# Making the modulation vectors of a two-layer transformer later and in halves

**Profile.** The page is one execution under the profiler, slowest core; times in us unless marked ns, Lnnn a source line. Parts: engine busy times, 40 slices in busy tenths (PEclk is TensorE's granted clock), DMA queues, the critical chain, the costliest instruction groups (busy, mean ns, idle before and its releaser), DMA issues.

```text
span 2032.8 us, 34463 instructions
## 1 busy us (share of the span) xinstructions
PE 1953.1 (96%) x12636; PEld 1664.9 (82%) x12636; DVE 1057.8 (52%) x1966; ACT 891.4 (44%) x1513; POOL 1186.9 (58%) x904
## 2 busy tenths in 40 slices
PE   6999999999999999998999999899999999999997
PEld 3766676778888878887889999787899998879997
DVE  2169786626434322688647751885743038565402
ACT  3211444324333332434546654546554354555533
POOL 2333233343445455464586989565588876649895
PEclk8999999999999999999999999999999999999998
DMA  9899231234632333243444567433355564326563
GB/s 390 283 347 340 68 100 56 79 113 81 160 103 83 103 94 93 83 147 103 135 148 141 180 193 227 153 106 95 115 177 178 176 194 149 105 82 181 184 188 102
DMA packets 115688, 306.57 MB, mean 151 GB/s; under 512 B 29673, under 2 KB 44393, under 8 KB 115317
## 3 DMA queue, kind: packets, MB, share of 16 engines
q1 hardware_dynamic: 112664, 298.06, 45.4%
q10 hardware_dynamic: 2908, 6.90, 1.8%
HBM read 300.19 MB, written 8.06 MB: 152 GB/s over the span
## 4 chain that ended last, share of the span: by engine, by line
PE 39%; issue 34%; POOL 21%; DVE 4%; ACT 1%; POOLq 0%; ACTq 0%; DMA 0%; DVEq 0%
POOL w_lo L656 20%; PE bank L1173 11%; PE bank L1175 11%; PE bank L1174 11%; PE bank L1639 1%; PE bank L1640 1%; PE bank L1641 1%; DVE H L1892 1%; DVE rinv L1884 1%; PE bank L1818 1%; DVE u_lo L1892 1%; DVE nb L1884 0%; DVE v_lo L1892 0%; DVE up_g L1892 0%; ACT w_hi L697 0%
## 5 line engine op out<-in xcount | busy, mean ns | idle before, releaser
L656 POOL TENSOR_TENSOR w_lo<-raw,w_hi 128x512 fp32r<-128x512 f32 x884 | 1168.9, 1350 | 824.5 <-ACT w_hi L697 824.0
L697 ACT ACTIVATE w_hi<-raw 128x1024 fp32r<-128x1024 f32 x442 | 466.7, 1057 | 287.8 <-PE bank L1175 231.0
L1173 PE MATMUL bank<-h_hi,w_hi 128*128 128x256 f32 (+1 forms) x1280 | 433.5, 339 | 6.3 <-ACT V L706 2.4
L1175 PE MATMUL bank<-h_hi,w_lo 128*128 128x256 f32 (+1 forms) x1280 | 425.6, 333 | 0.0
L1174 PE MATMUL bank<-h_lo,w_hi 128*128 128x256 f32 (+1 forms) x1280 | 425.6, 332 | 0.0
L1173 PEld LDWEIGHTS bank<-h_hi,w_hi 128*128 128x128 f32 x1280 | 241.0, 188 | 53.8 <-issue 20.5
L1175 PEld LDWEIGHTS bank<-h_hi,w_lo 128*128 128x128 f32 x1280 | 241.1, 188 | 26.4
L1174 PEld LDWEIGHTS bank<-h_lo,w_hi 128*128 128x128 f32 x1280 | 241.2, 188 | 25.4 <-issue 0.2
L1173 PE MATMUL bank<-u_hi,w_hi 128*128 128x272 f32 (+1 forms) x736 | 213.7, 290 | 3.2 <-DVE u_lo L1892 3.2
L1174 PE MATMUL bank<-u_lo,w_hi 128*128 128x272 f32 (+1 forms) x736 | 211.3, 287 | 0.0
L1175 PE MATMUL bank<-u_hi,w_lo 128*128 128x272 f32 (+1 forms) x736 | 211.1, 287 | 0.0
(11 more groups left out here) (341 smaller groups left out, 3688.4 us busy)
## 6 DMA issues: line engine op xcount, KB each, us to landing
raw<-in_wstream SPq DMA_DIRECT2D x442, 512.0 KB, 3.6
ada_raw<-in_wada SPq DMA_DIRECT2D x96, 512.0 KB, 6.4
biash<-rpb_by_offset SPq DMA_DIRECT2D x64, 64.0 KB, 2.9
rpb_by_offset<-in_rpb SPq DMA_DIRECT2D x16, 224.0 KB
bias_by_distance<-vec ACTq DMA_DIRECT2D x1, 3264.0 KB
bias<-bias_by_distance SPq DMA_DIRECT2D x2, 1632.0 KB, 9.0
X<-in_x_in ACTq DMA_DIRECT2D x1, 2048.0 KB, 11.7
bias<-bias_by_distance SPq DMA_DIRECT2D x2, 864.0 KB, 6.1
```

Source lines behind the costliest of these rows:

```text
L656: i = pool.tensor_tensor(w_lo[:, s, part], raw[:, s, part], w_hi[:, s, part].bitcast(F32), ALU.subtract)
L697: act.activation(w_hi[:, s, :], raw[:, s, :], ACT.Copy).then_inc(sem("w_hi_ready"), 1)
L1173: pe.matmul(o, hi, a_hi, start=start, stop=False)
L1175: return pe.matmul(o, lo, a_hi, start=False, stop=stop)
```

**Starting point.**

| | before |
|---|---|
| median of three runs | 2035.17 us (2031.12 to 2044.36) |
| the profiled execution's own time, and its span | 2034.59 us, 2032.8 us |
| TensorE busy | 1953.1 us (96%) |
| VectorE busy | 1057.8 us (52%) |
| ScalarE busy | 891.4 us (44%) |
| GpSimd busy | 1186.9 us (58%) |
| DMA bytes | 306.57 MB |

**Computes.**

```python
for l in range(2):
    mod = (silu(c) @ w_ada[l] + b_ada[l])[:, None, :]
    sh1, sc1, g1, sh2, sc2, g2 = split(mod, 6, axis=-1)
    mod_c = silu(c_ctx) @ w_ada[l] + b_ada[l]            # w_ada[l]: 1024 x 6144, 24 MB
    csh1, csc1, cg1, csh2, csc2, cg2 = split(mod_c, 6, axis=-1)
    h = rmsnorm(x, norm1_g[l]) * (1 + sc1) + sh1
    hc = rmsnorm(xc, norm1_g[l]) * (1 + csc1) + csh1
    p = h @ w_in[l]                                       # GLU, q, k, v, gates
    ...                                                   # the same of hc, in layer 0 in full
    y_conv = conv_branch(p[..., :GLU_END], ...)           # depthwise convolution of 31 taps
    y_attn = merge_heads(neighbourhood_attention(q, k, v, k_c, v_c, na_rpb[l])) @ w_na_out[l]
    x = x + g1 * gated_merge(p[..., QKV_END:], y_conv, y_attn, w_out[l])
    h2 = rmsnorm(x, norm2_g[l]) * (1 + sc2) + sh2
    x = x + g2 * conv_ffn(h2, w_up[l], ffn_dw[l], ffn_dw_b[l], w_down[l])
```

**Change tried.** Layer 0's group 0 is made in two halves of the features, from a reordered stream: units 0 and 1 give shift and scale of features 0 to 511, units 2 and 3 those of the rest. x is loaded first, in two pieces on SyncE's queue, and the first norm's squares are summed on VectorE instead of by eight matmuls. The first four slabs take the first half's feature tiles, then the second half's. The 12 units of layer 1 leave layer 0's input projections; they are loaded again in pieces of 512 KB into memory that is free for a while, and made in four batches: shift and scale 1 ("mixed", in layer 0's second norm), gate 1 and shift 2 ("between", in layer 1's first norm), scale 2 ("merged", ahead of layer 1's output projection) and gate 2 ("mixed1", in layer 1's second norm). There they stand where filling matmuls stood. "Merged" and "mixed1" fill two of the array's four column groups.

```diff
+LATE = {"mixed": (3, range(ADA_PIECES), 7), "between": (4, range(ADA_PIECES), 5),
+        "merged": (5, range(0, ADA_PIECES, 2), 5), "mixed1": (5, range(1, ADA_PIECES, 2), 7)}
+LATE_EARLY = 5
...
+            def halved_chunks(i, tag):
...
+                a, b = range(4), range(4, DC)
+                block(a, (0, 1))
+                ada_half(2)
+                block(a, (2,))
+                ada_half(3)
+                block(a[0:2], (3,))
+                ada_half_turn(1)
+                block(a[2:4], (3,))
+                ada(ADA_GROUP)
+                block(b, (0, 1))
+                block(b, (2,))
+                block(b, (3,))
...
+            def late_pieces(batch, lo, hi):
+
+                g, pieces, b = LATE[batch]
+                if lo == 0:
+                    pe.wait_ge(sem(f"ada_late_{batch}"), 16 * len(pieces))
+                    pe.wait_ge(*after("cs_late", int(batch in ("merged", "mixed1"))))
+                    claim(b)
+                for n in range(lo, hi):
+                    k, half = divmod(pieces[n], 2)
+                    for j in range(2):
+                        q = 32 * (2 * half + j)
+                        mm = pe.matmul(bank[b][q:q + 32, :], cs_late[:, k, :], late_at[batch][n][:, 2 * j:2 * j + 2, :],
+                                       start=k == 0, stop=k == DC - 1, tile_position=(0, q))
+                    mm.then_inc(*done("ada_slab_read", ADA_PIECES * g + pieces[n]))
...
+            def norm_sum(tag, T, summed=True, before=(0, 0), behind=0, reader="norm_root", total=rinv, late=None):
+
+                if late:
+                    late_pieces(late, 0, LATE_EARLY * len(LATE[late][1]) // ADA_PIECES + 1)
...
+                if late:
+                    late_pieces(late, LATE_EARLY * len(LATE[late][1]) // ADA_PIECES + 1, len(LATE[late][1]))
                 if behind:
-                    keep_busy(7, behind)
+                    keep_busy(6, behind)
...
             def network1(layer):
                 T = n_tok(layer)
                 if layer == 0:
-                    norm_sum((layer, 1), T_BOTH)
+                    norm_sum((layer, 1), T_BOTH, False)
                 else:
-                    norm_sum((layer, 1), T_BOTH, False, (0, 6), 11)
+                    norm_sum((layer, 1), T_BOTH, False, late="between")
                 if layer == 0:
-                    for u in range(ADA_GROUP):
-                        ada(u)
-                    ada_turn(0)
-                    keep_busy(5, 7)
+                    ada_half(0)
+                    ada_half(1)
+                    ada_half_turn(0)
+                    keep_busy(7, 7)
 
                 def ada_here(i):
 
-                    if layer:
+                    u = i + 3
+                    if layer or u > ADA_FIRST:
                         return
-                    u = i + 3
                     if u % ADA_GROUP == 0:
                         ada_turn(u // ADA_GROUP - 1)
-                    ada(u)
+                    if u < ADA_FIRST:
+                        ada(u)
...
                     if m == 0:
-                        keep_busy(0, (5, 7)[layer])
+                        if layer:
+                            late_pieces("merged", 0, DC)
+                        else:
+                            keep_busy(0, 5)
...
-                norm_sum((layer, 2), T, False, (7, (4, 6)[layer]), (9, 8)[layer])
+                norm_sum((layer, 2), T, False, late=("mixed", "mixed1")[layer], behind=(0, 4)[layer])
```

More of the change, by code:

```diff
@@ L118, in build @@
                                             "meta_sq", "meta_hi", "wi_part", "r1", "r2", "tabs")})
+    GROUP.update({n: "vector_part" for n in ("half_scale", "scale2_ready", "gate2_ready", "cs_late_part")})
+    GROUP.update({n: "modulation" for n in ("cs_late", "ada_half_mod", "ada_mod", "mod_ready")})
+    GROUP.update({"ada_half_out": "ada_part_out", "ada_half_turned": "ada_turned"})
     seen = {}
@@ L226, in build @@
         at_lo = at("at_lo", [QC, T_BOTH], F32R, q_at + QC * T_BOTH * 4)
+        V_at = top[0]
         V = sb("V", [4, 512])
@@ L234, in build @@
         cv_lo = at("cv_lo", [CONV_C, T_BOTH], F32R, cv_at)
+        bias_at = top[0]
         biash = sb("biash", [2, 2, 256])
@@ L500, in ada_landed, with whole, upper @@
             return f"ada_landed{ada_area(u)}", 16 * ADA_UNIT * len(uses)
+        def whole(name, offset):
+            return at(name, [4, 256], F32, offset)
+        def upper(t, i):
+            return t[:, 4 * i:4 * i + 4, SEQ:T_BOTH]
+        h_raw = at("h_raw", [2 * DC, T_BOTH], F32, h_at)
+        late_at = {
+            "mixed": [whole(f"late_a{i}", o) for i, o in enumerate(
+                [V_at, bias_at] + [g_at + 4096 * p for p in range(DC)] + [q_at + 4096 * p for p in range(4)] + [up_at, up_at + 4096])],
+            "between": [whole(f"late_b{i}", o) for i, o in enumerate(
+                [q_at + 3 * 4096, V_at, bias_at, cv_at, cv_at + 4096] + [g_at + 4096 * p for p in range(FF_C // 2)])],
+            "merged": [upper(gates, i) for i in range(4)] + [upper(X, 0), upper(X, 1), upper(h_raw, 0), upper(h_raw, 1)],
+            "mixed1": [upper(h_raw, 2), upper(h_raw, 3)] + [upper(gates, i) for i in range(4)] + [upper(X, 0), upper(X, 1)]}
+        assert g_at + FF_C // 2 * 4096 <= q_at + 3 * 4096
         block = ctx.enter_context(nc.Block())
@@ L523, in load_ada, with load_late @@
                     sp.dma_start(ada_raw[:, ADA_UNIT * ada_area(u) + q, :], A["wada"][ADA_UNIT * u + q]).then_inc(sem(name), 16)
+            def load_late(batch, n):
+                g, pieces, _ = LATE[batch]
+                src = A["wada"][ADA_PIECES * g + pieces[n]].rearrange("p (r t) -> p r t", r=4)
+                sp.dma_start(late_at[batch][n], src).then_inc(sem(f"ada_late_{batch}"), 16)
             def spread_rows(layer, h):
@@ L535, in load_bias @@
                 elif layer:
-                    sp.wait_ge(*after("attn_max", (layer - 1, HEADS - 2 + h, 1)))
+                    sp.wait_ge(*after("ada_slab_read", ADA_PIECES * 5 - 1))
                 for t in range(2):
@@ L543, in load_bias @@
                             .then_inc(*done(f"bias_in{h % 2}", (layer, h, t, r), 16))
-            for u in range(ADA_GROUP - 1):
-                load_ada(u)
+            for i in range(2):
+                sp.dma_start(X[:, 4 * i:4 * i + 4, :], A["x_in"][:, 4 * i:4 * i + 4, :]).then_inc(*done(f"x_in{i}", 0, 16))
             load(0)
             load(1)
-            load_ada(ADA_GROUP - 1)
+            load_ada(0)
+            load_ada(1)
             load(2)
             load(3)
-            for u in range(ADA_GROUP, ADA_GROUP + 3):
+            for u in range(2, ADA_GROUP + 2):
                 load_ada(u)
-            for i in range(RING, 2 * RING):
-                load(i)
+            load(4)
+            load(5)
+            load_ada(ADA_GROUP + 2)
+            load(6)
+            load(7)
             start = 2 * RING
@@ L601, in _ @@
                     up_slab = gate + 4 * DC
+                    loads(gate + 22)
+                    sp.wait_ge(*after("attn_pv", (0, HEADS // 2 - 1)))
+                    load_late("mixed", 0)
+                    sp.wait_ge(*after("attn_max", (0, HEADS - 1, 1)))
+                    load_late("mixed", 1)
+                    for m in range(DC):
+                        loads(gate + 24 + m)
+                        sp.wait_ge(*after("merged", (0, m)))
+                        load_late("mixed", 2 + m)
+                    sp.wait_ge(*after("chunk", (0, "branch", DC - 1)))
+                    for n in range(2 + DC, ADA_PIECES):
+                        load_late("mixed", n)
                     loads(up_slab + 1)
@@ L610, in _ @@
                         spread_rows(1, h)
-                else:
+                    loads(up_slab + 12)
+                    sp.wait_ge(*after("ada_slab_read", ADA_PIECES * 4 - 1))
+                    sp.wait_ge(*after("vec_out", 0))
+                    for n in range(5):
+                        load_late("between", n)
+                    down_slab = up_slab + 2 * FF_C
+                    for m in range(FF_C // 2):
+                        loads(down_slab + 2 * m + 8)
+                        sp.wait_ge(sem("down_lo"), 2 * m + 2)
+                        load_late("between", 5 + m)
+                else:
+                    loads(gate + 16)
+                    sp.wait_ge(*after("ada_slab_read", ADA_PIECES * 5 - 1))
+                    for n in range(4):
+                        load_late("merged", n)
+                    sp.wait_ge(*after("normed", ((1, 1), DC - 1, 1)))
+                    for n in range(4, 6):
+                        load_late("merged", n)
+                    sp.wait_ge(*after("chunk", (1, "v", 3)))
+                    for n in range(6, 8):
+                        load_late("merged", n)
+                    for n in range(2):
+                        load_late("mixed1", n)
+                    loads(gate + 30)
```

(170 more changed lines are left out.)

43 lines of the change are left out of this document (29 added, 14 removed).

**After the run.** The kernel now needs 1.9% more time.

The kernel became slower: 2074.45 us, median of four runs (2072.84 to 2075.77), against 2035.38 us before (four runs in this comparison). The ratio is 1.0186 with a 95% interval of 1.0151 to 1.0221. The forecast was 2025 us in a range of 2012 to 2038.

A forecast was written before the change was run, and what follows sets the result against it. The prediction took TensorE to bound the kernel, busy 1953 of 2032.8 us. Its terms, -4 (front), -13 (middle), +3 (norms' stretches) and +4 (turns), sum to -10 us: 2025 us, between 2012 and 2038.

The forecast's parts named there:

- The front: Start of the kernel: first products start near 35 us instead of 45.85, less waits and moved work; net about -4 us.
- The middle: Between 130 and 207 us: twelve units and three turns leave, 24 us of TensorE, of which 13 us count as gain.
- VectorE's idle time behind 207 as slack: Middle stretch: VectorE, busy 66.38 of 69 us, can use its idle time after 207 us, so 13 of 24 us count.
- The norms' stretches: Moved products run in the norms' stretches, mostly replacing filling matmuls of like length; half batches half fill the array: about +3 us.
- four turns: Four turns of the moved modulation work, now in the open, cost 4 us.
- The rival of the prediction: Late loads arrive after TensorE reaches the norms: some 4 us in each of four places, about 2044 us; no separate chance given.

**Why the prediction was wrong.**

The main cause of the slowdown is a wait to which the prediction gave no term. In layer 0's up projection the change makes SyncE's queue, which issues all weight loads in order, wait for a store of 3264 KB, so that a piece of layer 1's modulation weights can go into the memory that the store reads. The queue stood for 41.9 us; TensorE ran out of weight slabs and stood still for 24.3 us. With that wait alone put behind 16 more slabs, the kernel took 2049.45 us in place of 2074.45; and the kernel before with nothing but that wait added took 2056.86 in place of 2035.30.

So the step that failed first is that the late loads cost nothing in the sum. The prediction looked at when they arrive, and not at what waits behind them in their queue. The line, `sp.wait_ge(*after("vec_out", 0))`, is in the change, outside the lines printed above, and the trace of the kernel before nearly gives its cost. There the store goes out at 490.8 us and its last packets move between 540 and 545. In the kernel after the queue came to the wait at 498.0 us, when TensorE had some five and a half slabs left, at 5.62 us each, which lasted until 530; once the wait was over, at 539.9, it took 14.3 us until the next slab was loaded, split and in use.

The prediction's sum had four terms, -10 us in all.

- **The front, -4 us: it was +3.8.** The first norm's modulation was to be made in halves, so that the input layer starts near 35 us in place of 45.85, with two units and a turn moved behind the start. The start came at 37.5 us. The largest part of the miss is the cost of the two units, put at about 3.4 us together: made in halves they write two of the array's four column groups, and each took 3.63 us, where a whole unit with as many products took 1.92. The Trainium skill, page "TensorEngine Tiling (Array Packing)", section "Tiling Modes", counts four tiles of 32 columns and says that tiles operate independently; the trace agrees as far as two groups took nearly twice the time of four for as many products. The first twelve products also ran at the lower clock level (granted clock 0.50), some 2.3 us that had no term. No run tested the front by itself; three further kernels with the same front were 4.5 to 4.7 us behind at the same product.
- **The middle, -13 of 24 us: right in mechanism, wrong in size.** Layer 1's units leave the projections of q, k and v (two of the twelve stood ahead of the 130 us that the prediction names, at 120.7 and 128.8). VectorE was named as the next limit, with the convolution's taps, the rope's buffers and the attention's first maxima, and that is what the trace shows: TensorE's busy time between 138 and 207 us fell by 15.3 us, VectorE's did not. But the gain up to the fifth slab of the attention's gates was 3.0 us (4.7 in the two kernels with the waits moved), about VectorE's 2.6 idle us inside the stretch. The step that failed is "with VectorE's idle time behind 207 as slack": that idle time, 10.7 us, lies behind the first maxima, and the first gate slab waits for a copy of V that ScalarE makes behind the exponentials of these maxima. With 8 of the 31 taps left out and the store's wait put late, the fifth gate slab came 21.9 us earlier than with all taps, and the kernel took 2022.35 us; the same taps left out of the kernel before gave nothing (2037.73 against 2035.30). Each is one run. A copy of V ahead of the exponentials was not tried.
- **The norms' stretches, +3 us: too small; four turns, +4 us: not too small.** Layer 1 gave back 14 us. 5.5 of them are loads, which had no term: ten pieces went out in one run ahead of a weight slab, and put between the slabs, with the store's wait late in both, they let the kernel take 2043.94 us in place of 2049.45. Another 4.2 us came from the batch ahead of the output projection, which fills half the array: 7.07 us where filling matmuls took 3.19, and where a full batch with twice the products took 7.3. The half batch in layer 1's second norm cost 1.2 us. Layer 0's second norm, with a full batch, cost 0.9 us with its turn. Each of the four turns made TensorE lose 0.4 to 1.2 us against the kernel before.
- **The rival of the prediction**, late loads that arrive after TensorE reaches the norms, did not occur: no late piece shows among TensorE's waits. What came late were the weights behind them. Its 2044 us do not follow from its own terms either: four waits of 4 us and no gain in the middle, with -4, +3 and +4, add up to some 2054.

With the two repairs of the queue, the store's wait late and the ten pieces between slabs, the kernel is still 0.46% slower than before (interval 0.30 to 0.61%). In that trace the middle wins back the 4.7 us that the front had lost, and behind layer 1's second norm TensorE is 8.7 us behind.

**What to carry to other kernels.**

A queue that issues loads in order is an engine like any other: before a wait is put into it, look up in the trace when that wait is met, and count how many of the loads behind it are needed sooner. Before work is taken from the busiest engine, look at the next busiest in the same stretch and at the order in which its results are needed: idle time that lies behind the result is no slack. Small work moved into a stretch that seems free brings its loads and its shape along; here a batch that filled half the array took the time of a full one.

**What the runs showed of the hardware.**

A store of 3264 KB that reads 12 partitions ran from 492.1 to 539.9 us, about 70 GB/s (3.34 MB by 47.8 us), for the most part alone; the loads that went out behind it, late pieces and slabs, moved up to 420 GB/s in slices of 2 us. Eight slab halves of 512 columns, each multiplied into 32 columns of the array, took 1.92 us in four column groups and 3.63 us in two. After 24 us without a product TensorE's clock stood at half, and the next slab took 1.7 us more than its neighbours; the idle time itself cost fourteen times as much.
